# Feed-forward output tiles behind single units, one sample unit per group, rotation sums on GpSimd, and a new order at stage changes and first loads

**Trace summary.** How to read it: one execution, slowest core, us unless ns; L and a number is a source line. 1 busy time by engine, 2 the same in 40 slices (tenths; PEclk the granted TensorE clock), 3 DMA queues, 4 the chain that set the end, 5 groups by cost and what they waited for, 6 DMA issues and landing times.

```text
span 2018.8 us, 32705 instructions; the slowest of 8 cores (2003.4 to 2018.8 us)
## 1 busy us (share of the span) xinstructions
PE 1873.7 (93%) x11362; PEld 916.7 (45%) x11362; DVE 1068.1 (53%) x1576; ACT 734.7 (36%) x1192; POOL 254.9 (13%) x463
## 2 busy tenths in 40 slices
PE   3899899989989989999999996899998999999998
PEld 2455454544545534444444443444444444444443
DVE  2577666766767754333334456567653433333444
ACT  2565444444456650111111145567664111111110
POOL 3111110110112120000000013333321000000000
PEclk8999999999999999999999998899999999999999
DMA  9663654626446351634023044000043242130303
GB/s 183 175 135 111 151 116 128 156 89 154 130 111 147 112 130 21 97 60 63 11 37 48 1 63 63 1 1 1 1 71 44 42 63 34 30 48 1 48 36 137
DMA packets 103837, 153.98 MB, mean 76 GB/s; under 512 B 6464, under 2 KB 56640, under 8 KB 103616
## 3 DMA queue, kind: packets, MB, share of 16 engines
q0 software_dynamic: 59920, 59.91, 21.0%
q1 hardware_dynamic: 43760, 91.97, 14.6%
HBM read 167.08 MB, written 48.76 MB: 107 GB/s over the span
## 4 chain that ended last, share of the span: by engine, by line
PE 82%; DMA 6%; DVE 5%; issue 4%; ACT 2%; POOL 1%; DVEq 0%; ACTq 0%; SPq 0%; POOLq 0%
PE PS L296 72%; DMA ss_out<-R 2%; DMA R<-state 1%; DMA R<-w_ret_in 1%; PE PS L622 1%; PE PS L306 1%; DVE R L1444 1%; PE PS L489 1%; PE PS L351 1%; PE PS L355 1%; PE PS L620 1%; DVE R L1514 1%; DMA R<-xp 1%; DVE R L1338 1%; PE PS L579 1%
## 5 line engine op out<-in xcount | busy, mean ns | idle before, releaser
L296 PE MATMUL PS<-R 128*128 128x512 bf16 (+3 forms) x8600 | 1655.6, 349 | 72.8 <-DVE R L1429 15.3
L296 PEld LDWEIGHTS PS<-R 128*128 128x128 bf16 (+1 forms) x8600 | 765.6, 99 | 877.3 <-issue 176.4
L1063 ACT ACTIVATE R<-PS 128x512 bf16<-128x512 f32 (+1 forms) x220 | 114.7, 522 | 797.9 <-PE PS L296 797.9
L1429 DVE TENSOR_TENSOR R<-R,PS 128x512 bf16<-128x512 bf16 (+1 forms) x220 | 128.6, 593 | 463.5 <-PE PS L296 441.9
L1444 DVE TENSOR_TENSOR R<-R,PS 128x1024 f32<-128x1024 f32 x192 | 234.5, 1222 | 117.9 <-PE PS L296 114.4
L1364 DVE TENSOR_TENSOR R<-R,PS 128x1024 f32<-128x1024 f32 x64 | 78.2, 1221 | 88.8 <-PE PS L296 88.8
L1359 DVE SCALAR_TENSOR_TENSOR R<-R,PS 128x1024 f32<-128x1024 f32 x60 | 73.3, 1221 | 64.9 <-PE PS L489 64.9
L1654 POOL DMA_DIRECT2D R<-w_ffn_in x24 | 21.8, 911 | 650.0 <-PE PS L296 615.8
L1275 DVE TENSOR_TENSOR R<-PS,R 128x1024 bf16<-128x1024 bf16 (+1 forms) x68 | 79.4, 1186 | 43.0 <-PE PS L306 42.9
L940 ACT ACTIVATE R<-R 128x1024 bf16<-128x1024 f32 (+1 forms) x68 | 71.3, 1050 | 41.6 <-DMA R<-xp 22.8
L1338 DVE SCALAR_TENSOR_TENSOR R<-R,PS 128x1024 f32<-128x1024 f32 x64 | 77.6, 1213 | 16.3 <-PE PS L355 16.1
(11 more groups left out here) (148 smaller groups left out, 1255.7 us busy)
## 6 DMA issues: line engine op xcount, KB each, us to landing
R<-state SPq DMA_DIRECT2D x64, 512.0 KB, 3.7
ss_out<-R SPq DMA_DIRECT2D x64, 512.0 KB, 3.3
R<-w_ffn_in POOLq DMA_DIRECT2D x16, 1024.0 KB, 15.7
R<-xp SPq DMA_DIRECT2D x16, 512.0 KB, 17.3
R<-w_ret_in POOLq DMA_DIRECT2D x8, 1024.0 KB, 15.7
R<-w_ffn_out POOLq DMA_DIRECT2D x8, 1024.0 KB, 17.6
yp<-R SPq DMA_DIRECT2D x16, 512.0 KB, 2.9
R<-w_ffn_in POOLq DMA_DIRECT2D x8, 768.0 KB, 11.5
```

Source lines behind the costliest of these rows:

```text
L296: i = pe.matmul(out, lhsT=lhsT, rhs=rhs, start=j == 0, stop=j == len(terms) - 1)
L1063: act.activation(out=m.sgls[n % 2][:, 0:w], in_=bank(2 * (n % 2))[:, 0:w], func=AF.Silu).then_inc(*e.sl.inc(l, n))
L1429: dve.tensor_tensor(out=m.aTs[(5 * gi + si) % 2][:, u, 0:w], in0=m.sgls[n % 2][:, 0:w], in1=bank(2 * (n % 2) + 1)[:, 0:w], op=ALU.mult).th ...
```

**Starting point.**

| what | value |
| --- | --- |
| median of 3 runs | 2027.4 us (2025.02 to 2029.52) |
| the profiled execution, its time | 2020.52 us |
| the same, span of its slowest core | 2018.8 us |
| spans of the 8 cores | 2003.4 to 2018.8 us |
| TensorE busy | 1873.7 us, 93% |
| VectorE busy | 1068.1 us, 53% |
| ScalarE busy | 734.7 us, 36% |
| GpSimd busy | 254.9 us, 13% |

**Task.**

```python
xp = xp + mixer(rms_norm(xp))        # retention (4 heads) / window attention (16 query heads)
xs = xs + mixer(rms_norm(xs))        # the same, from a state / a cache
def swiglu(h, w_in, w_out):          # D_FF = 2816
    gu = h @ w_in
    g, u = gu[..., :D_FF], gu[..., D_FF:]
    return (silu(g) * u) @ w_out
xp = xp + swiglu(rms_norm(xp), w_ffn_in[layer], w_ffn_out[layer])
xs = xs + swiglu(rms_norm(xs), w_ffn_in[layer], w_ffn_out[layer])
```

**Modification.** Six things. (1) Feed-forward: one output tile (or two) follows each unit, in place of four behind the first unit of a slice; the banks follow the tile. (2) The sample tokens of a group are one unit, all its columns side by side in one bank pair, with one silu and one product, and the four last output tiles of the group stand behind it. (3) Retention: the two sums of the rotary embedding go from VectorE to GpSimd. (4) At the second chunk of a head the sample output uses another bank and is issued and added earlier, the sample rotation stands ahead of the next projection's rotation, and the padding of the sample operands ahead of the head's addition. (5) Stage changes: four normalizations of the attention input move from ahead of the blocks into blocks 0 to 3, the feed-forward input of the second layer follows one block later, and the order of output tiles, projections and transposes is new. (6) First loads: weights are queued without waiting for one another, and the prompt tiles behind the first two wait for weights; the cache loads come ahead of some feed-forward weights.

```diff
+def units_of(gi, si):
+    return GROUPS[gi] if si < 4 else 1
+
+def tiles_behind(gi, si, u):
+    if si == 4:
+        return [(gi, t) for t in range(12, 16)]
+    if si == 0:
+        return [(gi - 1, NT)] if u == 0 and gi > 0 else []
+    return [(gi, 4 * si - 4 + j) for j in ((0,), (1, 2), (3,), ())[u]]
+
+def out_bank(l, gi, t):
+    if l == 0 and gi == NG - 1:
+        return (4, 6, 4, 4)[t % 4] if t < 12 else (4, 2, 4, 2, 6)[t - 12]
+    return 4 if t % 2 == 0 else 6
+
+def block_norm(n):
+    return (3, n - 4) if n > 3 else (2, 13 + n)
...
 # TensorE, chunk of retention
+        if c == 1 and h > 0:
+            sample_head_out(h - 1, 3)
...
-        if c == 1 and h > 0:
-            pe.wait_ge(*e.otg.at(ph, pc))
-            sample_head_out(h - 1, 6)
...
             if c == 1 and h > 0:
-                pe.wait_ge(*e.otgs.at(h - 1))
+                pe.wait_ge(*e.xa.at("rs", h - 1))
             head_out(ph, pc, 2)
...
             pe.wait_ge(*e.sg.at(nh, nc_))
-            if c == 1 and h > 0:
-                pe.wait_ge(*e.xa.at("rs", h - 1))
             qk_unit(g + 1, cc)
...
 # TensorE, feed-forward unit
-            i = acc(bank(b + j)[:, 0:w], [(wt[:, dc, u * 128:(u + 1) * 128], HT[:, dc, tok:tok + w]) for dc in range(8)])
+            for v in [u] if si < 4 else range(G):
+                c0 = 0 if si < 4 else v * NS
+                i = acc(bank(b + j)[:, c0:c0 + w], [(wt[:, dc, v * 128:(v + 1) * 128], HT[:, dc, tok:tok + w]) for dc in range(8)])
...
 # TensorE, the loop of a feed-forward stage
-            for u in range(GROUPS[gi]):
+            for u in range(units_of(gi, si)):
                 ffn_unit(1, gi, si, u)
-                if u == 0:
-                    pg, ps = (gi, si - 1) if si > 0 else (gi - 1, 4)
-                    ffn_out(1, pg, ps, [(e.ht, (3, NT))] if gi == 0 else ())
...
+                for g, t in tiles_behind(gi, si, u):
+                    ffn_out(1, g, t, [(e.xa, ("as",))] if (g, t) == (0, 4) else [(e.ht, (3, NT))] if (g, t) == (0, 12) else ())
...
 # TensorE, block of attention
-        if n > 2:
-            pe.wait_ge(*e.xa.at("a", n - 2))
-            norm_tr(3, n - 3, 6)
+        pe.wait_ge(*(e.xa.at("a", n - 2) if n > 1 else e.ht.at(2, 13) if n == 1 else e.xa.at("f", 0, NG * (NT + 1) - 1)))
+        norm_tr(*block_norm(n), 6)
...
 # VectorE
-        dve.tensor_tensor(out=out[:, 0, t0:t0 + 256], in0=m.ta[:, 0, :], in1=m.tb[:, 1, :], op=ALU.subtract)
-        dve.tensor_tensor(out=out[:, 1, t0:t0 + 256], in0=m.ta[:, 1, :], in1=m.tb[:, 0, :], op=ALU.add).then_inc(*e.rope.inc(g, u))
...
+        if c == 1 and h > 0:
+            sample_head_add(h - 1, 3)
         state_p(h, c)
+        if c > 0:
+            pad(q)
...
-        if c == 1 and h > 0:
-            sample_head_add(h - 1, 6)
-        if c > 0:
-            pad(q)
+        if c == 0:
+            sample_rope(h)
         if g + 1 < 4 * RH:
             rope_unit(g + 1, c % 4)
         if c == 0:
-            sample_rope(h)
             sample_mask(h)
...
 # GpSimd
+    def rope_sum(g, u):
+
+        out = (m.qrs, m.krs)[u % 2][g % 2]
+        t0 = (u // 2) * 256
+        pool.wait_ge(*e.rm.at(g, u))
+        if g >= 2:
+            pool.wait_ge(*e.o_ps.at((g - 2) // 4, ((g - 2) % 4) * 4 + 3))
+        pool.tensor_tensor(out=out[:, 0, t0:t0 + 256], in0=m.ta[:, 0, :], in1=m.tb[:, 1, :], op=ALU.subtract)
+        pool.tensor_tensor(out=out[:, 1, t0:t0 + 256], in0=m.ta[:, 1, :], in1=m.tb[:, 0, :], op=ALU.add).then_inc(*e.rope.inc(g, u))
+
...
+        if 4 * h + c // 4 + 1 < 4 * RH:
+            rope_sum(4 * h + c // 4 + 1, c % 4)
...
     load_q(0)
+    load_rope(0)
     load_k(0)
-    load_rope(0)
     pool.wait_ge(*e.mset.at(0))
     norm_rs(0, 0)
     norm_rs(0, 1)
-    pool.wait_ge(*k.wq(QKS[0]).at("rq", 0))
     load_v(0)
     norm_rs(0, 2)
     norm_rs(0, 3)
-    pool.wait_ge(*k.wb(QKS[0]).at("rk", 0))
     load_g(0)
...
 # SyncE
-    for t in range(4):
+    for t in range(2):
         load_x(t)
...
-    sp.wait_ge(*k.wq(VS[0]).at("rv", 0))
+    sp.wait_ge(*k.wq(QKS[0]).at("rq", 0))
+    load_x(2)
+    load_x(3)
+    sp.wait_ge(*k.wb(QKS[0]).at("rk", 0))
     sp.dma_start(out=X[0:NS, NT, :], in_=din["xs"][:, :]).then_inc(*e.xs_in.inc(0))
-    for t in range(4, 8):
-        load_x(t)
+    load_x(4)
+    load_x(5)
     load_s0(0)
```

More of the change, by code:

```diff
@@ L70, in unit_no @@
 def unit_no(gi, si, u):
-    return 5 * sum(GROUPS[:gi]) + si * GROUPS[gi] + u
+    return sum(4 * G + 1 for G in GROUPS[:gi]) + si * GROUPS[gi] + u
+def units_of(gi, si):
[10 more added lines that the diff above has]
+    return 4 if t % 2 == 0 else 6
 def qk_bank(g, u):
@@ L558, in ffn_out @@
         wt = W(fo, [G, D])
+        si = t // 4
         aT = m.aTs[(5 * gi + si) % 2]
-        if si == 0:
+        j = gi * (NT + 1) + t
+        b = out_bank(l, gi, t)
+        if t == 0:
             pe.wait_ge(*k.wq(fo).at("fo", l, gi))
[L562 to L573, removed]
-                for hf in range(2):
[L575 to L581, removed]
+        pe.wait_ge(*e.mu.at(l, unit_no(gi, si, units_of(gi, si) - 1)))
+        if t in (0, 1) and gi > 0:
+            pe.wait_ge(*e.xa.at("f", l, gi * (NT + 1) - (1 if t == 0 else 2)))
+        elif t > 1 and not (l == 0 and gi == NG - 1 and t in (13, NT)):
+            pe.wait_ge(*e.xa.at("f", l, j - 1 if l == 0 and gi == NG - 1 and (t % 4 == 3 or t % 4 == 0) else j - 2))
+        for sig, key in first:
+            pe.wait_ge(*sig.at(*key))
+        if t < NT:
+            for hf in range(2):
+                i = acc(bank(b + hf), [(aT[:, u, (t % 4) * 128:(t % 4) * 128 + 128], wt[:, u, hf * 512:(hf + 1) * 512]) for u in range(G)])
+        else:
+            for u in range(G):
+                for hf in range(2):
+                    i = pe.matmul(bank(b)[hf * NS:(hf + 1) * NS, :], lhsT=aT[:, u, 0:NS], rhs=wt[:, u, hf * 512:(hf + 1) * 512],
+                                  start=u == 0, stop=u == G - 1)
+        i.then_inc(*e.fo_ps.inc(l, j))
     def front(n):
@@ L778, in pe_program @@
     qk_unit(0, 2)
+    qk_unit(0, 1)
     qk_unit(0, 3)
@@ L807, in pe_program @@
     norm_tr(1, 15, 7)
[L808 to L815, removed]
+    ffn_out(0, 0, 0, [(e.xa, ("r", L, NT - 1))])
+    pe.wait_ge(*e.xa.at("rs", L))
+    norm_tr(1, NT, 6)
+    for gi in range(NG - 1):
         for si in range(5):
-            if gi == 0 and si < 2:
-                continue
-            for u in range(G):
+            for u in range(units_of(gi, si)):
+                if gi == 0 and unit_no(gi, si, u) < 5:
+                    continue
@@ L834, in pe_program @@
[L834 to L838, removed]
+                for g, t in tiles_behind(gi, si, u):
+                    ffn_out(0, g, t, [(e.ht, (1, NT))] if (g, t) == (0, 1) else ())
+    gi = NG - 1
+    J = gi * (NT + 1)
+    for si in range(4):
+        for u in range(3):
+            ffn_unit(0, gi, si, u)
+            if u == 2 and si > 1:
+                pe.wait_ge(*e.xa.at("f", 0, J + 4 * si - 3))
+                norm_tr(2, 4 * si - 6, 6)
+                norm_tr(2, 4 * si - 5, 7)
+            for g, t in tiles_behind(gi, si, u):
+                ffn_out(0, g, t, [(e.ht, (2, 4 * si - 7))] if t % 4 == 1 and si > 1 else ())
+            if u == 0 and si > 1:
+                pe.wait_ge(*(e.xa.at("f", 0, J + 1) if si == 2 else e.ht.at(2, 3)))
+                norm_tr(2, 4 * si - 8, 6)
+                norm_tr(2, 4 * si - 7, 7)
@@ L839, in pe_program @@
+    ffn_unit(0, gi, 4, 0)
+    pe.wait_ge(*e.ht.at(2, 7))
+    norm_tr(2, 8, 6)
+    norm_tr(2, 9, 7)
+    ffn_out(0, gi, 12)
+    pe.wait_ge(*e.mu.at(0, unit_no(gi, 3, 2)))
     front_q(0, 0)
     front_q(0, 1)
[L841 to L847, removed]
+    ffn_out(0, gi, 13, [(e.mu, (0, unit_no(gi, 4, 0)))])
+    ffn_out(0, gi, 14)
+    pe.wait_ge(*e.ht.at(2, 9))
@@ L848, in pe_program @@
+    front(0)
+    ffn_out(0, gi, 15, [(e.xa, ("f", 0, J + 13))])
+    ffn_out(0, gi, NT, [(e.ht, (2, 8))])
+    norm_tr(2, 10, 4)
+    norm_tr(2, 11, 5)
+    pe.wait_ge(*e.qabq.at(0))
     front_q(1, 0)
     front_q(1, 1)
[L850 to L859, removed]
@@ L860, in pe_program @@
-    pe.wait_ge(*e.ht.at(2, NT))
+    pe.wait_ge(*e.qabk.at(0))
+    front(1)
+    pe.wait_ge(*e.xa.at("f", 0, J + 15))
+    front_tr(0, 2, 3)
+    pe.wait_ge(*e.ht.at(2, 11))
+    norm_tr(2, 12, 5)
     pe.wait_ge(*e.msk_in.at(2))
@@ L875, in pe_program @@
     cache_tr(0, 6)
-    pe.wait_ge(*e.ht.at(3, NT - 3))
-    norm_tr(3, NT - 2, 7)
+    pe.wait_ge(*e.ht.at(3, 12))
+    norm_tr(3, 13, 7)
     ffn_unit(1, 0, 0, 2)
-    pe.wait_ge(*e.ht.at(3, NT - 2))
+    pe.wait_ge(*e.ht.at(3, 13))
     cache_tr(1, 7)
@@ L886, in pe_program @@
     cache_tr(2, 7)
-    pe.wait_ge(*e.ht.at(3, NT - 1))
-    cache_tr(3, 6)
+    pe.wait_ge(*e.ht.at(3, 14))
+    norm_tr(3, 15, 6)
     ffn_unit(1, 0, 1, 0)
     cache_scores(2)
+    pe.wait_ge(*e.ht.at(3, 15))
+    cache_tr(3, 6)
+    ffn_unit(1, 0, 1, 1)
     cache_scores(3)
-    ffn_unit(1, 0, 1, 1)
+    ffn_unit(1, 0, 1, 2)
```

(213 more changed lines are left out.)

113 lines of the change are left out of this document (32 added, 81 removed).

**Predicted.** TensorE, busy 93% of the span, was taken as the bound, with 145 us idle to win. Terms of 9, 16, 15, 10 and 5 us sum to 55, cut to about 43: 1984 us, range 1962 to 2010.

**Outcome.** Run time went down by 2.9%.

The changed kernel takes 1970.9 us (median) against 2026.2 us: ratio 0.971, 95% interval 0.968 to 0.975, so about 55 us faster. The forecast was 1984 us, range 1962 to 2010.

A forecast was written before the change was run, and what follows sets the result against it.

The forecast's parts named there:

- First loads: At the kernel's start: prompt tiles asked for sooner shorten TensorE's 10.0 us wait for the first keys; 9 us won.
- Heads: At three head starts: earlier sample-output addition saves 3 x (3.4 + 2.8), sample rotation about 1 per head; 16 us after returns.
- Feed-forward: In the feed-forward: waits for short sample units' products (15.3 us) and four output tiles' additions (5.6 us) mostly go; 15 us.
- Change to attention: At the change to attention: 10.4 of 50 us idle, one 6.9 us wait behind; mixing projections into output tiles wins 10 us.
- Other stage changes: At the other two stage changes: perhaps 5 us won.
- The 12 us held back from the sum of 55: Over the whole kernel: part of the 55 us turns up as other waits, so about 43 us less was forecast.
- The way to a slower kernel that the prediction named: Retention: GpSimd's slow sums delay 60 chunks 1 us each; second half: first loads win nothing; 2040 us, chance of slower 0.06.

**Why the forecast was right, and where its terms were not.**

The main cause of the 55 us: TensorE no longer waits for short chains on other engines, with the matmuls unchanged. Its idle time fell by 40 us and its busy time by 11. Two things in the change cost time at the start, the later prompt tiles some 6 us of the whole and the sums on GpSimd some 9; the 55 us are what is left with them. The feed-forward order is the largest part: with the second layer's feed-forward put back alone its stretch took 459.7 us instead of 446.0, 13.7 us. For the first layer that was not undone, but its groups of four columns shrank alike (from 87.8 us, half of the 175.5 between the sample outputs at 917.8 and 1093.3, to 85.8), so about 27 us together is an estimate from these. At the change to attention some 13 us went, and the earlier sample output in retention is worth 7 to 12 us.

Direction, range and bounding engine were right. The terms were worse than the total:

- First loads, forecast 9 us won, measured 3.7 us lost. The prediction counted one wait, 10.0 us for the first keys, which hangs on prompt tiles that are loaded late, and said that these tiles are now asked for sooner. That wait did go (0.7 us now): tiles 4 and 5 are asked for at 23 to 27 us instead of 29 to 32. The failed step is that it counted nothing for what moved back: tiles 2 and 3 now wait for the first weights and are asked for at 15 to 17 us instead of 1.5, and TensorE waits 11.4 to 13.8 us on the eight cores for the norm of tile 2. With these two put back at the start, the first sample state step came at 67.0 us instead of 77.2. The sums on GpSimd cost the start as well: with them on VectorE the step came 5 to 9 us sooner, because a norm waits behind the sums and table loads in GpSimd's fixed order.
- Heads (the start of the second to fourth head), forecast 16 us. With the sample output put back alone retention behind the first head took 12.3 us more, and 7 against the slowest of the kernels that changed nothing there. The mechanism was right: the three waits of 3.4 us fell to 0.7 or less, and the 24 matmuls behind them now take 3.6 us at a granted clock of 1.00. The 1 us per head for the sample rotation did not come: the wait for it (2.2 us) went, and a wait of 2.1 us for ScalarE's sample keys, which was no wait before, took its place; matmuls behind that one are slow now, 3.75 us at a granted clock of 0.54. (The term's own addends, 3 x 6.2 and 1 per head, make about 22 us and not 20.)
- Feed-forward, forecast 15 us, some 27 by the estimate above. The mechanism was right and the term too small, for two reasons: it took 15 of 20.9 us of listed waits, of which the trace after has 0.9 left; and a wait costs more than its gap, since 13.7 us in a stage stand against 10.9 us of waits that came back (11.6 less 0.7), at the same granted clock. Of the 13.7, the spread of the output tiles is 3.7, and the other 10.0 go to the single sample unit and the tiles behind it.
- Change to attention, forecast 10 us for projections mixed into the output tiles, with the four norms that only move into the blocks as a cost. Measured from the last sample output of the first feed-forward to the sample tokens' scores, 262.8 us became 249.9. It came about as forecast: 15.1 us were won ahead of the first query transposes, where two waits for VectorE's rotary work, 5.3 and 6.9 us, shrank to one of 1.2, and 2.3 were lost in the blocks. What the forecast missed is that the moved norms are needed for it: with the projections mixed but the norms in a row ahead of the blocks again, this stretch took 263.2 us. In a block of 15 us the square and the copy of a norm run beside other work; in the row eight transposes of 0.6 us waited 2.35 us or more for them, three times. That row is not the old order, and the moved norms without the mixing were not run, so how the 13 us divide between the two is not shown.
- Other stage changes, forecast 5 us. The change to the second feed-forward gave 3.8, and what went there is TensorE's wait for the first cache keys, 2.2 to 3.9 us on the eight cores before and none now. The change to the first feed-forward can't be told from its first group of columns (102.2 us before, 97.7 after).
- The 12 us held back from the sum of 55 were not needed. That the undiscounted sum met the result is luck in part: the start was 13 us and the heads some 4 us too good, the feed-forward some 12 and the stage changes some 7 too small.

The way to a slower kernel that the prediction named, GpSimd too slow for the rotation sums and each chunk held up by 1 us, did not come: a chunk takes 9.46 us with the sums on either engine. Its second half did, the first loads won nothing. And the sums on GpSimd are no gain either: with them on VectorE the mean span was 1947.2 us instead of 1955.8.

Open: how much of an earlier start is left at the end. With tiles 2 and 3 asked for at the start the mean span was 1949.9 us, 6 less than the changed kernel's for a start 10 us earlier. Retention took 4 to 7 us longer in both kernels that started earlier, within the spread over the cores. A kernel with both put back was not run.

**What to carry to other kernels.**

Where one engine is over 90% busy and its work fixed, add up its waits by releaser and look for units too short to cover the chain behind them: merging a group's three or four 64-column units into one and spreading its back-to-back outputs gained 13.7 us in 460. A small piece with a long chain (a norm: square, root, copy, transpose) belongs inside a long block of other work and not in a row with its like: the row cost 13.5 us here. When loads or sums are put into an engine's fixed order, read what now stands behind them: the loss at the start came from loads and a norm step that now stand behind other work. Moving work to a less busy engine gained nothing here, since the engine it left was not the limit: GpSimd had time for the sums, no chunk got shorter, and the start got later.

**What the runs showed of the hardware.**

Waits can cost nearly as much again in the clock behind them. Behind the waits at a second head's start (2.2, 0.35, 0.36 and 3.4 us within 16 us) the 24 matmuls took 6.35 us at a granted clock of 0.55, near the 1.2 GHz level, against 3.60 us at 1.00 (2.4 GHz) a chunk later. With the sample output alone at its old place the wait of 3.4 us came back, and they took 5.12 us. The Trainium skill, "TensorE: Matmul & The Clock Gate", section "What's actually happening", says that the reduced clock is the default and that activity releases it; these rows agree as far as they go, with the low clock behind waits and the full one behind unbroken work.

By the profile GpSimd took 724 ns for a sum of 128x256 from float32 to bfloat16 that took VectorE 417 to 426 ns, 1.7 times as long; VectorE's rotary products, which read PSUM, took 691 and 680 ns with the sums on GpSimd and 679 and 675 before. The Trainium skill, "GPSIMD Engine Reference", section 4.1, puts GpSimd at about twice VectorE's time for two-input elementwise work; the trace has it a little better.
